# The first pair of gated-convolution input tiles moved ahead of the delta rule's tiles in the mixer's stream

## The diff under test

Tiles 16 and 17, the first pair of the gated convolution, come before the delta rule's tiles 0 to 11 and not after "ab". The local-attention, LRU and delta-rule constants rise by 22 each, T_END stays, and the points of `pace` move to unit 38 at 272 and unit 89 at 738. By the plan, the first convolution's 31 taps now stretch from 88 to 363 where they stretched from 288 to 375; the delta rule begins at 294 instead of 272.

```diff
-IN2_ORDER = (list(range(12, 16)) + list(range(12))
-             + ["ab", 16, 17, 28, 29, 54, 18, 19, 24, 25, 55, 26, 27, 20, 21, 56, 30, 31, 32, 57, 33, 22, 23, 58]
+IN2_ORDER = (list(range(12, 18)) + list(range(12))
+             + ["ab", 28, 29, 54, 18, 19, 24, 25, 55, 26, 27, 20, 21, 56, 30, 31, 32, 57, 33, 22, 23, 58]
              + [34, 35, 36, 37, 59, 38, 39, 40, 41, 60, 42, 43, 44, 45, 61, 46, 47, 48, 49, 62, 50, 51, 52, 53, 63])
...
-T_BAND, T_MEM, T_LRU, T_DELTA, T_PERIOD, T_AFTER, T_END = 90.0, 20.0, 70.0, 272.0, 46.0, 716.0, 1013.0
+T_BAND, T_MEM, T_LRU, T_DELTA, T_PERIOD, T_AFTER, T_END = 112.0, 20.0, 92.0, 294.0, 46.0, 738.0, 1013.0
...
-    pace = Pace((0, 0.0), (34, 250.0), (86, T_AFTER), (len(st.units), T_END))
+    pace = Pace((0, 0.0), (38, 272.0), (89, T_AFTER), (len(st.units), T_END))
```

## What the kernel has to compute

```python
proj = h @ w_in + b_in
(a_qkv, a_z, a_beta, a_alpha, b_glu, b_z, c_q, c_kv, c_z,
 d_x, d_z, e_q, e_z, gates) = jnp.split(proj, offsets, axis=-1)
# a: gated delta rule, 4 heads of 128, chunked
qkv = jax.nn.silu(_causal_dwconv(a_qkv, a_conv_w))        # 4 taps
...
ao = _gated_delta_rule(aq, ak, av, g, beta)
# b: gated convolution, 512 wide
glu_a, glu_b = jnp.split(b_glu, 2, axis=-1)
bu = glu_a * jax.nn.sigmoid(glu_b)
bu = _causal_dwconv(bu, b_dw_w, b_dw_b)                    # 31 taps
...
# c: local attention, window 128;  d: gated recurrence (LRU);  e: attention to a memory
co = _swa_sinks(cq, ck, cv, c_sinks, band_bias).reshape(B, S, BRANCH_WIDTH)
do = _rglru(dxc, d_w_a, d_b_a, d_w_x, d_b_x, d_lambda)
eo = jnp.einsum('bshd,bmhd->bhsm', eq, mk) ...
```

## Baseline

| | before |
|---|---|
| median of 3 runs | 3031.95 us (3028.99 to 3036.27) |
| profiled execution | 3026.25 us, span 3024.5 us |
| TensorE matmul busy | 2886.4 us, 95% of the span |
| TensorE weight load busy | 2287.1 us, 76% |
| VectorE busy | 1751.6 us, 58% |
| ScalarE busy | 1212.9 us, 40% |
| GpSimd busy | 625.3 us, 21% |

### One profiled run, no edit

How to read it: one execution, slowest core, us unless ns; L and a number is a source line. 1 busy time by engine, 2 the same in 40 slices (tenths; PEclk the granted TensorE clock), 3 DMA queues, 4 the chain that set the end, 5 groups by cost and what they waited for, 6 DMA issues and landing times. The chain is left out here.

```text
span 3024.5 us, 42543 instructions
## 1 busy us (share of the span) xinstructions
PE 2886.4 (95%) x16915; PEld 2287.1 (76%) x16915; DVE 1751.6 (58%) x2371; ACT 1212.9 (40%) x1847; POOL 625.3 (21%) x359
## 2 busy tenths in 40 slices
PE   8999898999999999999999999999999999989996
PEld 6675567788887888777777677787777788878885
DVE  4556767565554222765558777767565333348856
ACT  4334755443333112444642333424444333534233
POOL 1111013344442222430000000000000244422234
PEclk9999999999999999999999999999999999999998
DMA  4221000333336222343732212214232233456643
GB/s 157 95 86 72 22 22 12 128 129 109 111 112 229 91 91 95 139 168 100 133 91 64 68 57 68 75 53 151 95 122 94 87 112 125 154 202 252 228 146 125
DMA packets 146340, 337.97 MB, mean 112 GB/s; under 512 B 12640, under 2 KB 53856, under 8 KB 145888
## 3 DMA queue, kind: packets, MB, share of 16 engines
q1 hardware_dynamic: 119072, 270.49, 27.2%
q10 hardware_dynamic: 27072, 64.76, 5.5%
HBM read 234.54 MB, written 97.52 MB: 110 GB/s over the span
## 5 line engine op out<-in xcount | busy, mean ns | idle before, releaser
L2405 PE MATMUL psum<-normed_hi,w_hi 128*128 128x512 f32 x984 | 418.8, 426 | 3.4 <-PEq L185 3.4
L2407 PE MATMUL psum<-normed_hi,w_lo 128*128 128x512 f32 x984 | 386.3, 393 | 0.0
L2406 PE MATMUL psum<-normed_lo,w_hi 128*128 128x512 f32 x984 | 385.1, 391 | 0.0
L1556 POOL TENSOR_TENSOR w_lo<-raw,w_hi 128x1024 fp32r<-128x1024 f32 x79 | 197.8, 2504 | 656.1 <-ACT w_hi L1238 617.1
L2405 PEld LDWEIGHTS psum<-normed_hi,w_hi 128*128 128x128 f32 x984 | 186.0, 189 | 49.8 <-issue 14.6
L3798 POOL TENSOR_TENSOR w_lo<-raw,w_hi 128x1024 fp32r<-128x1024 f32 x1 | 3.4, 3415 | 1057.6 <-ACT w_hi L2047 1057.6
L2407 PEld LDWEIGHTS psum<-normed_hi,w_lo 128*128 128x128 f32 x984 | 185.4, 188 | 41.0
L2406 PEld LDWEIGHTS psum<-normed_lo,w_hi 128*128 128x128 f32 x984 | 186.3, 189 | 36.8 <-issue 6.2
L2047 ACT ACTIVATE buffer<-psum,par 128x512 f32<-128x512 f32 (+1 forms) x131 | 93.4, 714 | 270.9 <-PE psum L2407 256.6
L1238 ACT ACTIVATE w_hi<-raw 128x1024 fp32r<-128x1024 f32 x79 | 83.2, 1053 | 289.9 <-PE psum L1118 255.0
L1851 DVE TENSOR_TENSOR res<-psum,res 128x512 f32<-128x512 f32 x80 | 55.2, 690 | 211.2 <-PE psum L1118 211.2
(11 more groups left out here) (571 smaller groups left out, 7337.1 us busy)
## 6 DMA issues: line engine op xcount, KB each, us to landing
raw<-in_w_in SPq DMA_DIRECT2D x75, 512.0 KB, 4.6
scratch_in<-buffer ACTq DMA_DIRECT2D x59, 512.0 KB, 2.7
raw<-in_w_mlp SPq DMA_DIRECT2D x42, 512.0 KB, 3.6
scratch_gate<-gate_out ACTq DMA_DIRECT2D x60, 256.0 KB, 2.0
gate_in<-scratch_gate SPq DMA_DIRECT2D x27, 512.0 KB, 4.3
scratch_hid<-hidden_out ACTq DMA_DIRECT2D x44, 256.0 KB, 4.3
split_plain<-scratch_y SPq DMA_DIRECT2D x20, 512.0 KB, 7.6
raw<-in_w_br SPq DMA_DIRECT2D x18, 512.0 KB, 4.7
```

What stands on the lines that cost most here:

```text
L1556: pool.tensor_tensor(to[1].lo, to[0], to[1].hi.bitcast(F32), ALU.subtract).then_inc(w_lo, 1)
L2405: pe.matmul(out, hi, xh, start=k == 0, stop=False)
L2406: pe.matmul(out, hi, xl, start=False, stop=False)
L2407: mm = pe.matmul(out, lo, xh, start=False, stop=k == DC - 1)
```

## Measured

About level: a run takes 0.36% more time than it did.

The changed kernel takes 3040.44 us (median of 9 runs, 3037.87 to 3043.92) against 3031.31 us for the kernel before in the same comparison: ratio 1.0036, interval 1.0025 to 1.0046. It is slower, by some 9 to 11 us, and the forecast of a small gain was wrong. The profiled execution took 3040.33 us with a span of 3038.5 us.

What follows compares the result with a forecast made beforehand. TensorE was taken to bound the mixer, and the chain through ScalarE and VectorE the delta rule; 3 us less idle time and about 1 us of clock made 3 to 5 us gained, so 3028 us, range 3019 to 3038.

Steps and rivals of the forecast that it cites:

- The gain: Delta rule's first 120 us: TensorE's idle time falls from 10.45 to 7.3 us, 3 us gained.
- VectorE has 111 us free: Stage before the delta rule: VectorE's free time there takes most of the 31 taps, some 30 us of VectorE.
- four units move: Four projection units move to the stage before; the delta rule keeps about as many to hide its waits.
- The other side: Local attention's windows and the phase's end: TensorE waits some 8 us more, time 3037 us; chance of slower 0.16.
- three units fewer: Local attention: with three projection units fewer beside it, each window hides less, the reason given for some 8 us more waiting.
- the chances: Whole kernel: 0.34 faster, 0.5 same, 0.16 slower.
- 1 us from a higher clock: Delta rule: a single 3.7 us wait for VectorE, followed by clock 0.98 for 80 us, may go, with about 1 us of clock.

## Review

### Why the prediction was wrong

The main cause: the change made the kernel slower through the plan that came with it, the later constants and points of `pace`, and not through the move of the pair. With the old order of the tiles and only the new constants and pace the kernel took 3044.51 us, ratio 1.0048 to the kernel before (1.0035 to 1.0061); the changed kernel's ratio is 1.0036 (1.0025 to 1.0046). With the pair moved, but the LRU and the band (local attention's bias) back at their old places and local attention one projection unit earlier, it took 3032.22 us, ratio 1.0002 (0.9990 to 1.0014). In the two profiled executions the mixer took 15.1 us longer: 5.7 us in which TensorE sat idle and 9.4 us in which it ran the same matmuls at a lower clock.

- **The gain was sized rightly and then counted as if it were alone.** The prediction let the convolution's taps leave the delta rule's first chunks for 3 us less idle time of TensorE. In the first 147.4 us of the delta rule that time fell from 13.29 to 7.40 us; with the taps alone put back late it was 10.19, so the taps made 2.8 us of it, and 3.3 us in the whole delta rule. The remaining 3.1 us in those first 147.4 us came with the rest of the change and were not foreseen.
- **"VectorE has 111 us free" was the first step that failed.** The prediction put the taps into the stage before the delta rule at no cost, since VectorE had time there. Free time on average is not free time in a chain. In the profile one of these taps, 1.28 us, stands on VectorE right ahead of the LRU's last steps, whose result must be stored before the LRU's next load; TensorE waited 4.30 us for that load, and 2.73 us with the taps late. With the taps late the stage ahead of the delta rule was idle 5.81 us instead of 8.57: the 2.8 us lost there pay back nearly all of the 3.3 us.
- **The later plan was given no price in the sum, and this was the costlier failure.** The prediction said that four units move and the delta rule keeps as many to hide its waits; that the LRU and the band start 22 later was not in the sum. Taking these two back alone in the changed kernel lowered the idle time ahead of the delta rule from 8.57 to 4.85 us and the ratio to 1.0022 (1.0011 to 1.0033). On the kernel before, this shift alone cost 0.22% (0.12 to 0.32).
- **The other side was named with about the right size and the wrong reason.** The prediction put 8 us on local attention's 24 windows because "three units fewer" would stand beside them. No row was given for the 8 us, so the size was luck: TensorE's wait for the windows' scaled probabilities rose by 7.5 us, from 5.1 to 12.6. But the units beside the windows did not get fewer: from the first window to the last the profile has 764 matmuls of the projection before and 760 after. The three units went from the tail behind the last window (35 us from the last window to the phase's end before, 19 us after, by its start and the last projection matmul), and each unit takes as much plan as before, (1013 - 716) / 39 = 7.6 against (1013 - 738) / 36 = 7.6. What changed is where the units fall between the windows. In the longest wait, 3.05 us, ScalarE had to evict a unit and round the next weights before the window's exponentials; in two others, 2.21 and 1.53 us, VectorE's half of that rounding stood ahead of the scaling (read from the profile; no run moved these instructions alone). With local attention one unit earlier the wait fell to 8.4 us. As this was held for the unlikely side, the chances leaned the wrong way.
- **The clock went the other way.** The prediction hoped for 1 us from a higher clock. TensorE was busy 1025.98 us in the mixer instead of 1016.58, for the same matmuls. Where the granted clock is at the lower of its two levels, matmuls of 128x512 start 0.43 us apart and not 0.23 (start, duration; kernel after, at the lower level and then at the higher):

```profile
1826.68 0.63 PE L2407 MATMUL psum<-normed_hi,w_lo 128*128 128x512 f32 x1
1827.11 0.63 PE L2405 MATMUL psum<-normed_hi,w_hi 128*128 128x512 f32 x1
```
```profile
1828.75 0.40 PE L2407 MATMUL psum<-normed_hi,w_lo 128*128 128x512 f32 x1
1828.98 0.39 PE L2405 MATMUL psum<-normed_hi,w_hi 128*128 128x512 f32 x1
```

The Trainium skill, "TensorE: Matmul & The Clock Gate", Part 1, says that the gate knows two levels only, half and full. The trace agrees: 0.43 us is nearly twice 0.23 us.

Not settled: why parts that each cost time on the kernel before (0.74% for the windows' later place, 0.22% for the LRU and the band, 0.30% for the delta rule) cost 0.48% together; what makes up the 3.3 us that the windows still wait more after the shift by one unit; whether it matters that the windows moved by an odd number of units; why an eviction and a rounding ahead of a window's exponentials cost a wait in some windows and none in others (none in the kernel before at 2214 to 2216 us); and why the half clock follows one wait and not another.

The Trainium skill's "Perfetto Trace Analysis", Optimization Strategy, advises to interleave regimes whose busiest engines differ, and to look in each regime for the gaps on the chosen engine and for what they wait on. This kernel shows the limit of the first half: taps spread into a stage where VectorE was busy 133.40 of 247.30 us gave that stage 2.8 us of new idle time of TensorE.

### What to carry to other kernels

In a kernel woven by a static plan, a constant that moves a whole stage is a change of its own, and here it was dearer than the change that it served: try the plan without the move, and the move with each stage put back. A shift by a few units changes which work meets in an engine's order, though no engine gets more to do; look at the order on the engines that feed the critical one (here ScalarE's eviction against its exponentials, and VectorE's rounding against its scaling). A free share of an engine is not room in a chain: one instruction of 1.3 us in the wrong place delays what waits behind it.

### What the runs showed of the hardware

Part of the loss was clock, not waiting. In the kernel after, a wait of 4.30 us that ended at 1520.80 was followed by matmuls at half speed (four in 3.72 us, where four such took 1.96 us at 1485), and the granted clock was 0.66 on average from 1515 to 1525. The length of the wait alone does not decide: in the same execution a wait of 2.05 us at 1824 was followed by half speed too, and a wait of 3.19 us at 1485 was not. In the kernel before, a wait of 3.69 us at 1699 was, and one of 2.77 us at 1425 was not.

Two kernels that wait nearly the same can differ by more in clock than in waiting. In the profiled execution with the delta rule alone moved, TensorE was idle 1.8 us more in the mixer than in that of the kernel before (45.19 against 43.42 us) and busy 12.7 us more. The clock also varies between executions of one kernel, so two executions say little by themselves; but the granted clock averaged 0.986 in 53 executions of the kernel before (0.983 to 0.988), 0.984 in 9 of the changed kernel (0.982 to 0.986), and 0.986 again in 12 of the kernel whose loss was gone. Unrounded the first two means are 0.9859 and 0.9841; the difference of 0.0018 is worth some 5 to 6 us of 3030 (an estimate from these means), over half of the loss of 9 us.
